# Newton products of the odd heads go to the other half of the partitions and to a bank of their own

## The chip, the cores and the metric

The kernel runs as one program on the 8 cores of one Trainium2 chip. Core c computes rows 128c to 128c+127 of the prompt's output and one of the eight decode streams; every core runs the same instructions on different data, and no core talks to another. The metric is the device time in microseconds of the slowest core. The profile shows one execution on the slowest of its cores, core 1.

## The reference, cut to what matters

One layer of a hybrid encoder: an input projection, RWKV-7 time mixing (8 heads of 64) beside latent attention (8 heads), an output projection, and a squared-ReLU MLP. The part that the change touches is the RWKV-7 recurrence:

```python
def step(S, inp):
    r_t, w_t, k_t, v_t, kk_t, a_t = inp
    sa = jnp.einsum('bhij,bhj->bhi', S, -kk_t)
    S = S * w_t[..., None, :] + sa[..., :, None] * (kk_t * a_t)[..., None, :] + v_t[..., :, None] * k_t[..., None, :]
    return S, jnp.einsum('bhij,bhj->bhi', S, r_t)
```

The kernel computes it in chunks of 64 tokens. Within a chunk the tokens depend on one another through a unit triangular 64x64 matrix per head, and its inverse is needed. The inverse is built by Newton steps, X <- X (2I - A X), each of which needs two products of 64x64 matrices per head and chunk.

## The kernel before, in words

The program has three phases with a barrier between them. Phase one (tensors named `e_`) runs all rows of the prompt up to the core's own, nine tiles: tile 0 of 16 meta rows, tiles 1 to 7 of 128 rows (two chunks each), and the first half of the work of tile 8, the core's own. It carries the recurrent state through tiles 0 to 7. Phase two (`l_`) does the core's own tile and its decode stream of 16 rows: the recurrence, and attention head by head. Phase three (`c_`) does the output projection and the MLP.

No scheduler orders the work. Each engine runs through one list of steps written out by hand (`prefix_iteration`, `late_schedule`), in that order, and waits on semaphores. In iteration i of phase one the list puts the ten Newton products of tile i between the projections of tile i+2 and the preparation of tile i+1: T0, projection, X0, projection, T1, turn_latent and turn_lora, X1, projection, T2, lora_up, X2, projection, T3, decay, X3, projection, T4, through, X4, projection, scan. "T" is the step `newton_t`, the product A X, whose result VectorE takes out of PSUM as F = 2I - A X (L1252). "X" is the step `newton_x`, the product with F, taken out by ScalarE with a copy (L909 is the line of the copy helper, whoever calls it). TensorE waits for T's evacuation before X, and for X's before the next T. Tiles of 16 rows have three levels, those of 128 rows five (`LEVELS`).

One product is 16 matrix products of 64x64 (8 heads, 2 chunks), each of which the trace shows as two float32 passes, so 32 loads and 32 matmuls on L631. Chunk 0 lies on partitions 0 to 63 and chunk 1 on 64 to 127; before the change the result of a chunk goes to the same half as its operands, so two of the four 64x64 quadrants of the array are used. `gram` (L613) and `through` (L745) use all four.

All PSUM results of these steps share a ring of banks, four in phase one and three in phase two, where the fourth holds the attention output. A filling waits, before its first matmul, until the bank's last content has been taken:

```python
q = len(self.number)
if q >= len(self.banks):
    pe.wait_ge(self.S(f"{self.tag}_taken{q % len(self.banks)}"), q // len(self.banks))
```

Names of the prediction: `kn` are attention keys (evacuated at L1309 by VectorE and L909 by ScalarE), `qnT`, `q` and `qT` queries (L798 is the product, L1300 the evacuation of the turned queries), L1173 to L1176 the token shift, L1179 the keys' scaling, L1212 the decay sums, L1122 the latent norm.

Of the kernel before, what the change touches and what calls it, by code (L numbers as in the profile page):

```python
# [10 lines left out]
ALU = mybir.AluOpType  # L11
ACT = mybir.ActivationFunctionType
X = mybir.AxisListType.X
# [182 lines left out]
def out_rows(n, c, g):  # L196

    return rows_of(n, c ^ g if n == P else c)


# [172 lines left out]
def phase_mix(nc, io, K, kept, late):  # L373


    with ExitStack() as ctx:
# [219 lines left out]
        def _(pe):  # L596
# [28 lines left out]
            def both_chunks(u, name, v, n, lhs, rhs):  # L625
                m = min(n, CHUNK)
                bank = J.fill(pe, (u, name, v))
                for h in range(HEADS):
                    for ck in range(chunks_of(u)):
                        C = rows_of(n, ck)  # L630
                        last = pe.matmul(bank[C, CHUNK * h:CHUNK * h + m], lhs[C, h, 0:m], rhs[C, h, 0:m], start=True, stop=True)  # L631
                J.filled(last)

# [10 lines left out]
            for s, u, v in steps:  # L644
# [74 lines left out]
                if s == "newton_t":  # L719
                    if v:  # L720
                        J.wait_taken(pe, (u, "X", v - 1))
                    else:
                        for g in range(2):
                            J.wait_taken(pe, (u, "A", g))
                            J.wait_taken(pe, (u, "XC", g))
                    both_chunks(u, "T", v, n, XA if v else X0, IA)
                if s == "newton_x":
                    J.wait_taken(pe, (u, "T", v))
                    both_chunks(u, "X", v, n, F, XA if v else X0)
# [19 lines left out]
                if s == "scan_z":  # L749
                    if v == 0:  # L750
                        J.wait_taken(pe, (u, "X", LEVELS[n] - 1))
                    before = chunk_no(u, v) + (0 if late else 1)
# [155 lines left out]
        def _(act):  # L908
# [3 lines left out]
            for s, u, v in steps:  # L912
# [86 lines left out]
                if s == "newton_x":  # L999
                    bank, m = J.take(act, (u, "X", v)), min(n, CHUNK)  # L1000
                    J.taken(copy(XA[0:n, :, 0:m], heads(bank[0:n, :])[:, :, 0:m]), (u, "X", v))
                if s == "scan_z":
# [98 lines left out]
        def _(dve):  # L1101
# [25 lines left out]
            for s, u, v in steps:  # L1127
# [122 lines left out]
                if s == "newton_t":  # L1250
                    bank = J.take(dve, (u, "T", v))
                    J.taken(dve.scalar_tensor_tensor(F[0:n, :, 0:m], heads(bank[0:n, :])[:, :, 0:m], -1.0,  # L1252
                                                     twice_c[0:n, 0:m].unsqueeze(1).to_broadcast([n, HEADS, m]),
                                                     ALU.mult, ALU.add), (u, "T", v))
                if s == "scan_sa":
# [661 lines left out]
```

## Time and profile before

| | us |
|---|---|
| median of 3 runs | 880.56 |
| lowest, highest | 876.18, 885.93 |
| the profiled execution | 876.15 |
| its span on core 1, the slowest | 874.4 |
| shortest span of a core | 861.0 |
| TensorE busy | 730.9 (84%) |
| VectorE busy | 486.8 (56%) |
| ScalarE busy | 284.3 (33%) |

Phase one takes the first 468 us, phase two ends at 674, the rest is phase three. From 153 to 373 us iterations of phase one follow each other with a period of 44 us. In a timeline row the first number is the start in us from the span's start, the second the time until the row's last instruction ends; a value in brackets is how long the engine had been idle, and what ended that.

### The profile page before, as it was taken

The numbers are of one execution on the slowest core, as the hardware profiler recorded it, in microseconds if no ns is written. First come the engines' busy times: TensorE is split into PE (matmuls) and PEld (weight loads), VectorE is DVE, ScalarE is ACT, GpSimd is POOL, SyncE is SP. The second block draws the span as 40 slices with busy tenths as digits, with TensorE's granted clock in tenths as the row PEclk, the third lists the DMA queues.
The fourth block names the chain that finished last, engine by engine and source line by source line (L and its number), as shares of the span: only waits on it lengthen the run. The fifth ranks groups of instructions, "written<-read, shape, count | busy, mean of one in ns | idle before, by whom it ended". The sixth has DMA issues, their size and how long they took to land. (4 is left out here: it accounts for less than half of the span.)

```text
span 874.4 us, 19205 instructions; the slowest of 8 cores (861.0 to 874.4 us)
## 1 busy us (share of the span) xinstructions
PE 730.9 (84%) x8259; PEld 579.3 (66%) x8259; DVE 486.8 (56%) x905; ACT 284.3 (33%) x533; POOL 145.4 (17%) x146
## 2 busy tenths in 40 slices
PE   0568989999999999994898879897976739999993
PEld 0245677777777777683666547565744738999993
DVE  3665656676767666645532462344151475886556
ACT  0332223333333323232332222333243414765440
POOL 0003303121212120102000160110100002773000
PEclk9987789999999999997698975587787857999997
DMA  8910101010101011104202400000004952997830
GB/s 219 243 37 9 53 1 54 1 54 2 54 1 54 3 29 49 30 2 131 97 1 81 141 1 2 1 1 2 1 0 120 285 188 80 258 281 248 262 125 27
DMA packets 43305, 70.67 MB, mean 81 GB/s; under 512 B 4066, under 2 KB 33826, under 8 KB 43220
## 3 DMA queue, kind: packets, MB, share of 16 engines
q1 hardware_dynamic: 43220, 69.43, 26.5%
q8 instruction: 66, 1.08, 0.5%
q14 instruction: 19, 0.16, 0.1%
HBM read 63.07 MB, written 1.25 MB: 74 GB/s over the span
## 5 line engine op out<-in xcount | busy, mean ns | idle before, releaser
L631 PEld LDWEIGHTS e_R<-k_work 64*64 64x64 f32 (+1 forms) x2336 | 77.5, 138 | 37.5 <-issue 16.4
L631 PE MATMUL e_R<-k_work 64*64 64x64 f32 (+1 forms) x2336 | 87.8, 225 | 12.2 <-DVE k_work L1252 8.5
L1587 PE MATMUL c_b<-c_xT,c_w_hi 128*128 128x288 f32 x320 | 86.2, 363 | 8.4 <-DVE k_work L1745 6.1
L638 PE MATMUL e_wide<-e_wh,e_hT_hi 128*128 128x480 f32 (+1 forms) x216 | 58.0, 414 | 22.6 <-DVE e_hT_lo L1167 15.9
L1588 PE MATMUL c_b<-c_xT,c_w_lo 128*128 128x144 f32 x320 | 76.6, 239 | 0.0
L1587 PEld LDWEIGHTS c_b<-c_xT,c_w_hi 128*128 128x128 f32 x320 | 65.2, 204 | 8.9 <-DVE c_w_lo L1718 6.4
L909 ACT ACTIVATE k_work<-e_R 128x512 f32<-128x512 f32 (+4 forms) x74 | 38.0, 538 | 87.3 <-PE e_R L631 80.7
L1588 PEld LDWEIGHTS c_b<-c_xT,c_w_lo 128*128 128x128 f32 x320 | 66.2, 207 | 0.0
L1587 PE MATMUL c_b<-c_hid,c_w_hi 128*128 128x288 f32 x256 | 62.6, 340 | 1.7 <-POOL c_hid L1788 1.7
L1788 POOL TENSOR_TENSOR c_hid<-k_work,c_hid 128x144 fp32r<-128x144 f32 x32 | 45.3, 1434 | 102.9 <-ACT c_hid L1677 102.7
L638 PEld LDWEIGHTS e_wide<-e_wh,e_hT_hi 128*128 128x128 f32 (+1 forms) x216 | 39.2, 191 | 32.8 <-issue 18.0
L1588 PE MATMUL c_b<-c_hid,c_w_lo 128*128 128x144 f32 x256 | 58.8, 230 | 0.0
L638 PE MATMUL e_wide<-e_wh,e_hT_lo 128*128 128x480 f32 (+1 forms) x216 | 56.7, 407 | 0.0
L1252 DVE SCALAR_TENSOR_TENSOR k_work<-e_R,k_const 128x512 f32<-128x512 f32 (+1 forms) x38 | 24.9, 656 | 53.4 <-PE e_R L631 53.2
L638 PE MATMUL e_wide<-e_wl,e_hT_hi 128*128 128x480 f32 (+1 forms) x216 | 53.2, 388 | 0.0
L1718 DVE TENSOR_TENSOR c_w_lo<-k_work,c_w_hi 128x2048 fp32r<-128x2048 f32 x18 | 41.3, 2293 | 20.8 <-ACT c_w_hi L1669 20.8
L1587 PEld LDWEIGHTS c_b<-c_hid,c_w_hi 128*128 128x128 f32 x256 | 48.1, 188 | 1.9 <-issue 1.9
L1588 PEld LDWEIGHTS c_b<-c_hid,c_w_lo 128*128 128x128 f32 x256 | 48.9, 191 | 0.0
L638 PEld LDWEIGHTS e_wide<-e_wh,e_hT_lo 128*128 128x128 f32 (+1 forms) x216 | 39.5, 191 | 9.5 <-issue 2.2
L638 PEld LDWEIGHTS e_wide<-e_wl,e_hT_hi 128*128 128x128 f32 (+1 forms) x216 | 37.3, 180 | 7.9
L1669 ACT ACTIVATE c_w_hi<-k_work 128x2048 fp32r<-128x2048 f32 x18 | 34.4, 1911 | 14.3 <-PE c_b L1588 14.0
L1259 DVE COPY k_work<-e_R 64x256 f32<-64x256 f32 (+1 forms) x30 | 12.5, 420 | 35.3 <-PE e_R L764 35.1
(394 smaller groups left out, 1364.4 us busy)
## 6 DMA issues: line engine op xcount, KB each, us to landing
k_work<-w_up SPq DMA_DIRECT2D x8, 1024.0 KB, 6.7
k_work<-w_down SPq DMA_DIRECT2D x8, 1024.0 KB, 5.4
k_work<-w_all SPq DMA_DIRECT2D x3, 1920.0 KB, 15.6
e_own_raw<-w_own SPq DMA_DIRECT2D x4, 1024.0 KB, 6.6
k_ln<-w_up SPq DMA_DIRECT2D x4, 1024.0 KB, 8.6
k_cT<-w_up SPq DMA_DIRECT2D x4, 1024.0 KB, 7.3
k_ln<-w_down SPq DMA_DIRECT2D x4, 1024.0 KB, 5.6
k_cT<-w_down SPq DMA_DIRECT2D x4, 1024.0 KB, 5.6
```

The costliest lines, as they stand in the source:

```text
L631: last = pe.matmul(bank[C, CHUNK * h:CHUNK * h + m], lhs[C, h, 0:m], rhs[C, h, 0:m], start=True, stop=True)
L638: last = pe.matmul(bank[0:rows, 0:cols.stop - cols.start], lhs[:, k, 0:rows], rhs[:, k, cols], start=a == 0 and k == 0, stop=a == 2 and k ...
L909: copy = lambda out, in_, **more: act.activation(out, in_, ACT.Copy, **more)
L1252: J.taken(dve.scalar_tensor_tensor(F[0:n, :, 0:m], heads(bank[0:n, :])[:, :, 0:m], -1.0, twice_c[0:n, 0:m].unsqueeze(1).to_broadcast([n, H ...
L1259: last = dve.tensor_copy(by_pair(SA[R, :])[:, g], by_pair(bank[out_rows(n, v, g), :])[:, g])
L1587: pe.matmul(bank[:, 0:2 * MINE], hi, x_.rearrange("p a n -> p (a n)"), start=first, stop=False, skip_group_check=True)
L1588: return pe.matmul(bank[:, 0:MINE], lo, x_[:, 0, :], start=False, stop=last, skip_group_check=True)
L1669: act.activation(shaped(w_hi[q % SPLIT], q), shaped(raw[q % RAW], q), ACT.Copy).then_inc(S("w_hi"), 1)
L1718: dve.tensor_tensor(shaped(w_lo[q % SPLIT], q), shaped(raw[q % RAW], q), shaped(w_hi[q % SPLIT], q).bitcast(F32), ALU.subtract).then_inc(S ...
L1788: pool.tensor_tensor(hid[:, f, 1, :], act_out[f % 3][:, :], hid[:, f, 0, :].bitcast(F32), ALU.subtract)\
```

## The change

The product of head h and chunk c goes to the half c XOR (h mod 2) of the partitions, and even and odd heads have a bank each. So a product fills two banks of the ring where it filled one, each with half as many columns. The even heads' bank is evacuated in one instruction of 128 partitions by 256 columns, the odd heads' in two of 64 by 256, each of which reads one half of the partitions and writes the other. Each wait for a product becomes a wait for both of its banks. In tiles of 16 rows nothing crosses, but there too a product has two banks and two evacuations.

```diff
+def newton_pieces(n, g):
+
+    if n < P or not g:
+        return [(slice(0, n), slice(0, n))]
+    return [(rows_of(n, c), out_rows(n, c, g)) for c in range(2)]
...
             def both_chunks(u, name, v, n, lhs, rhs):
                 m = min(n, CHUNK)
-                bank = J.fill(pe, (u, name, v))
+                banks, ends = [J.fill(pe, (u, name, v, g)) for g in range(2)], [None, None]
                 for h in range(HEADS):
                     for ck in range(chunks_of(u)):
-                        C = rows_of(n, ck)
-                        last = pe.matmul(bank[C, CHUNK * h:CHUNK * h + m], lhs[C, h, 0:m], rhs[C, h, 0:m], start=True, stop=True)
-                J.filled(last)
+                        C, g, at = rows_of(n, ck), h % 2, CHUNK * (h // 2)
+                        ends[g] = pe.matmul(banks[g][out_rows(n, ck, g), at:at + m], lhs[C, h, 0:m], rhs[C, h, 0:m],
+                                            start=True, stop=True)
+                for g in range(2):
+                    J.filled(ends[g], (u, name, v, g))
...
                 if s == "newton_x":
-                    J.wait_taken(pe, (u, "T", v))
+                    for g in range(2):
+                        J.wait_taken(pe, (u, "T", v, g))
...
                 if s == "newton_x":
-                    bank, m = J.take(act, (u, "X", v)), min(n, CHUNK)
-                    J.taken(copy(XA[0:n, :, 0:m], heads(bank[0:n, :])[:, :, 0:m]), (u, "X", v))
+                    m = min(n, CHUNK)
+                    for g in range(2):
+                        bank = J.take(act, (u, "X", v, g))
+                        for to, src in newton_pieces(n, g):
+                            last = copy(XA[to, g:HEADS:2, 0:m], heads(bank[src, 0:PAIRS * CHUNK])[:, :, 0:m])
+                        J.taken(last, (u, "X", v, g))
...
                 if s == "newton_t":
-                    bank = J.take(dve, (u, "T", v))
-                    J.taken(dve.scalar_tensor_tensor(F[0:n, :, 0:m], heads(bank[0:n, :])[:, :, 0:m], -1.0,
-                                                     twice_c[0:n, 0:m].unsqueeze(1).to_broadcast([n, HEADS, m]),
-                                                     ALU.mult, ALU.add), (u, "T", v))
+                    for g in range(2):
+                        bank = J.take(dve, (u, "T", v, g))
+                        for to, src in newton_pieces(n, g):
+                            rows = to.stop - to.start
+                            last = dve.scalar_tensor_tensor(F[to, g:HEADS:2, 0:m], heads(bank[src, 0:PAIRS * CHUNK])[:, :, 0:m], -1.0,
+                                                            twice_c[to, 0:m].unsqueeze(1).to_broadcast([rows, PAIRS, m]),
+                                                            ALU.mult, ALU.add)
+                        J.taken(last, (u, "T", v, g))
```

VectorE in phase one, from the latent norm through the evacuations of T0 and T1 to the keys' scaling, before and then after (line numbers shift by 16 and more):

```order
L1122 SCALAR_TENSOR_TENSOR k_work<-k_p,k_work,k_kvg 128x256
L1252 SCALAR_TENSOR_TENSOR k_work<-e_R,k_const 128x512
L1173 TENSOR_TENSOR k_work<-k_work,k_p 128x640
L1174 TENSOR_TENSOR k_work<-k_work,k_mu 128x640
L1176 TENSOR_TENSOR k_p<-k_p,k_work 128x640
L1252 SCALAR_TENSOR_TENSOR k_work<-e_R,k_const 128x512
L1179 TENSOR_TENSOR k_work<-k_p,k_kk 128x512
```

```order
L1138 SCALAR_TENSOR_TENSOR k_work<-k_p,k_work,k_kvg 128x256
L1271 SCALAR_TENSOR_TENSOR k_work<-e_R,k_const 128x4x64
L1271 SCALAR_TENSOR_TENSOR k_work<-e_R,k_const 64x4x64 x2
L1189 TENSOR_TENSOR k_work<-k_work,k_p 128x640
L1190 TENSOR_TENSOR k_work<-k_work,k_mu 128x640
L1192 TENSOR_TENSOR k_p<-k_p,k_work 128x640
L1271 SCALAR_TENSOR_TENSOR k_work<-e_R,k_const 128x4x64
L1271 SCALAR_TENSOR_TENSOR k_work<-e_R,k_const 64x4x64 x2
L1195 TENSOR_TENSOR k_work<-k_p,k_kk 128x512
```

Each evacuation of T has become three instructions at the same place; nothing else has moved.

TensorE in phase two, around T4 and X4 of the core's own tile, with the bank (l_R0 to l_R2) that each fills; L600 with l_PT0 turns the decode stream's queries, qT0 and qT1. Before:

```order
L600 MATMUL l_R0<-k_const,l_PT0 96x16 x4
L600 MATMUL l_R1<-k_const,l_PT0 96x16 x4
L631 MATMUL l_R2<-k_work 64x64 x16
L745 MATMUL l_ZY<-k_p,k_work 64x64 x16
L745 MATMUL l_ZY<-k_p,l_QP 64x64 x16
L631 MATMUL l_R0<-k_work 64x64 x16
L600 MATMUL l_R1<-k_const,l_lg 128x128
```

And after:

```order
L607 MATMUL l_R2<-k_const,l_PT0 96x16 x4
L607 MATMUL l_R0<-k_const,l_PT0 96x16 x4
L638 MATMUL l_R1<-k_work 64x64 x2
L638 MATMUL l_R2<-k_work 64x64 x2
...
L756 MATMUL l_ZY<-k_p,k_work 64x64 x16
L756 MATMUL l_ZY<-k_p,l_QP 64x64 x16
L638 MATMUL l_R0<-k_work 64x64 x2
L638 MATMUL l_R1<-k_work 64x64 x2
...
L607 MATMUL l_R2<-k_const,l_lg 128x128
```

T4 had a bank (l_R2) whose last content was older than the turned queries; now it also fills l_R2 right after qT0 did.

TensorE in phase two, from T1 to T2 of the own tile; L600 turns the normed queries (qnT), L798 is the query product, L822 the keys kn. Before:

```order
L822 MATMUL l_R0<-k_cT,k_ln 128x512 x2
L631 MATMUL l_R1<-k_work 64x64 x16
L600 MATMUL l_R2<-k_const,l_PT1 128x128 x3
L798 MATMUL l_R0<-l_w_qb,l_PT1 128x384 x3
L798 MATMUL l_R1<-l_w_qb,l_PT1 128x384 x3
L631 MATMUL l_R2<-k_work 64x64 x16
L822 MATMUL l_R0<-k_cT,k_ln 128x512 x2
L822 MATMUL l_R1<-k_cT,k_ln 128x16 x2
L631 MATMUL l_R2<-k_work 64x64 x16
```

And after:

```order
L834 MATMUL l_R2<-k_cT,k_ln 128x512 x2
L638 MATMUL l_R0<-k_work 64x64 x2
L638 MATMUL l_R1<-k_work 64x64 x2
...
L607 MATMUL l_R2<-k_const,l_PT1 128x128 x3
L810 MATMUL l_R0<-l_w_qb,l_PT1 128x384 x3
L810 MATMUL l_R1<-l_w_qb,l_PT1 128x384 x3
L638 MATMUL l_R2<-k_work 64x64 x2
L638 MATMUL l_R0<-k_work 64x64 x2
...
L834 MATMUL l_R1<-k_cT,k_ln 128x512 x2
L834 MATMUL l_R2<-k_cT,k_ln 128x16 x2
L638 MATMUL l_R0<-k_work 64x64 x2
```

The turned qnT now fills the bank that kn's first block has just filled, and T2, which fills l_R0 and l_R1, the one that kn's second block has.

## Rows read from the trace of the kernel before

**Rows 1.** The page, costliest groups: line, engine, op, count | busy, mean ns

```profile
L631 PE MATMUL e_R<-k_work 64*64 64x64 f32 (+1 forms) x2336 | 87.8, 225 | 12.2 <-DVE k_work L1252 8.5
```

**Rows 2.** Stretches, TensorE: from:to, length, busy (count), granted clock, DMA share, GB/s

```profile
197.00:241.00 44.00, 42.81 (x691) 1.00 0.09 28
491.00:511.00 20.00, 19.00 (x254) 0.99 0.15 49
517.00:571.00 54.00, 47.09 (x330) 0.50 0.00 1
```

**Rows 3.** Timeline, weight loads of a Newton product, of through, of a gram

```profile
291.39 1.01 PEld L631 LDWEIGHTS e_R<-k_work 64*64 64x64 f32 x32 [0.34 <-issue]
...
292.26 0.60 PEld L745 LDWEIGHTS e_ZY<-e_p,k_work 64*64 64x64 f32 x32
...
308.40 1.49 PEld L613 LDWEIGHTS e_R<-k_work 64*64 64x64 f32 x96 [0.17 <-issue]
```

**Rows 4.** Timeline, evacuations: ScalarE whole, halves, 128x256; VectorE halves

```profile
294.81 0.60 ACT L909 ACTIVATE k_work<-e_R 128x512 f32<-128x512 f32 x1 [2.66 <-PE e_R L631]
...
297.37 0.78 ACT L909 ACTIVATE k_work<-e_ZY 64x256 f32<-64x256 f32 x2 [1.96 <-PE e_ZY L621]
...
299.48 0.85 DVE L1259 COPY k_work<-e_R 64x256 f32<-64x256 f32 x2 [0.83 <-PE e_R L764]
...
321.47 0.37 ACT L909 ACTIVATE k_cT<-e_R 128x256 f32<-128x256 f32 x1
```

**Rows 5.** Timeline of iteration 2, T0 (at 180.66) to T2

```profile
183.35 0.83 DVE L1173 TENSOR_TENSOR k_work<-k_work,k_p 128x640 f32<-128x640 f32 x1 [0.46 <-DMA k_work<-scratch_carry]
...
187.88 0.69 DVE L1252 SCALAR_TENSOR_TENSOR k_work<-e_R,k_const 128x512 f32<-128x512 f32 x1
...
190.74 0.86 ACT L909 ACTIVATE k_work<-e_R 64x256 f32<-64x256 f32 x2
...
191.83 1.15 PE L631 MATMUL e_R<-k_work 64*64 64x64 f32 x32
```

**Rows 6.** Timeline of iteration 2, T3 to X4

```profile
197.85 1.15 PE L631 MATMUL e_R<-k_work 64*64 64x64 f32 x32
...
200.16 0.69 DVE L1212 TENSOR_TENSOR k_work<-e_R,k_work 128x512 f32<-128x512 f32 x1 [0.42 <-PE e_R L698]
...
205.25 0.69 DVE L1252 SCALAR_TENSOR_TENSOR k_work<-e_R,k_const 128x512 f32<-128x512 f32 x1
...
206.00 1.15 PE L631 MATMUL e_R<-k_work 64*64 64x64 f32 x32 [0.62 <-DVE k_work L1252]
```

**Rows 7.** Timeline, X0 of iteration 6 and X1 of iteration 7

```profile
360.52 1.15 PE L631 MATMUL e_R<-k_work 64*64 64x64 f32 x32 [1.26 <-DVE k_work L1252]
...
417.47 1.98 PE L631 MATMUL e_R<-k_work 64*64 64x64 f32 x32 [2.15 <-DVE k_work L1252]
```

**Rows 8.** Timeline of phase two, own tile: keys and queries, T2, T4, X4

```profile
486.60 1.38 DVE L1309 COPY l_kT<-l_R 64x512 f32<-64x512 f32 x2
...
488.12 5.66 PE L798 MATMUL l_R<-l_w_qb,l_PT 128*128 128x384 f32 x12 [0.84 <-DVE l_kT L1309]
...
496.81 1.20 ACT L909 ACTIVATE l_kT<-l_R 64x512 f32<-64x512 f32 x2 [1.31 <-PE l_R L822]
...
497.05 1.01 PEld L631 LDWEIGHTS l_R<-k_work 64*64 64x64 f32 x32
...
514.06 1.09 PE L631 MATMUL l_R<-k_work 64*64 64x64 f32 x30
...
517.82 0.34 DVE L1300 COPY l_qTs<-l_R 96x64 f32<-96x64 f32 x2
...
518.81 1.97 PE L631 MATMUL l_R<-k_work 64*64 64x64 f32 x32 [1.94 <-DVE k_work L1252]
```

**Rows 9.** Timeline of phase two, decode stream: key block 1 evacuated, T2

```profile
610.44 1.20 ACT L909 ACTIVATE l_kT<-l_R 64x512 f32<-64x512 f32 x2 [3.59 <-PE l_R L822]
...
610.69 0.56 PE L631 MATMUL l_R<-k_work 16*16 16x16 f32 x16
```

More of the change, by code:

```diff
@@ L720, in _ @@
                     if v:
-                        J.wait_taken(pe, (u, "X", v - 1))
+                        for g in range(2):
+                            J.wait_taken(pe, (u, "X", v - 1, g))
                     else:
@@ L750, in _ @@
                     if v == 0:
-                        J.wait_taken(pe, (u, "X", LEVELS[n] - 1))
+                        for g in range(2):
+                            J.wait_taken(pe, (u, "X", LEVELS[n] - 1, g))
                     before = chunk_no(u, v) + (0 if late else 1)
@@ L999, in _ @@
                 if s == "newton_x":
-                    bank, m = J.take(act, (u, "X", v)), min(n, CHUNK)
-                    J.taken(copy(XA[0:n, :, 0:m], heads(bank[0:n, :])[:, :, 0:m]), (u, "X", v))
+                    m = min(n, CHUNK)
+                    for g in range(2):
+                        bank = J.take(act, (u, "X", v, g))
+                        for to, src in newton_pieces(n, g):
+                            last = copy(XA[to, g:HEADS:2, 0:m], heads(bank[src, 0:PAIRS * CHUNK])[:, :, 0:m])
+                        J.taken(last, (u, "X", v, g))
                 if s == "scan_z":
@@ L1250, in _ @@
                 if s == "newton_t":
-                    bank = J.take(dve, (u, "T", v))
-                    J.taken(dve.scalar_tensor_tensor(F[0:n, :, 0:m], heads(bank[0:n, :])[:, :, 0:m], -1.0,
-                                                     twice_c[0:n, 0:m].unsqueeze(1).to_broadcast([n, HEADS, m]),
-                                                     ALU.mult, ALU.add), (u, "T", v))
+                    for g in range(2):
+                        bank = J.take(dve, (u, "T", v, g))
[5 more added lines that the diff above has]
+                        J.taken(last, (u, "T", v, g))
                 if s == "scan_sa":
```

## The prediction

> **What bounds the kernel now.** I read the page first: L631, the Newton products, is TensorE's costliest group of phase one, 2336 matmuls with 87.8 us busy [rows 1]. Then the stretches: in one whole iteration TensorE is busy for 42.81 of 44.00 us at the full granted clock (1.00, 2.4 GHz), so phase one looks bound by TensorE, and each microsecond cut from it looks like a gain [rows 2]. The third view, the timeline, is what that sum has to be checked against. Each product is followed by an evacuation and by one more step on TensorE, and the next product waits for the evacuation. Where that other step is long (a projection, some 1.9 us) the evacuation is hidden; where it is short, or where VectorE or ScalarE come late from other work, there is nearly no slack: X4 already waits 0.62 us for VectorE [rows 6], X0 of iteration 6 waits 1.26 [rows 7], and T2 of iteration 2 starts at 191.83, 0.23 after X1's evacuation has ended (190.74 + 0.86) [rows 5]. So two chains run side by side at almost the same length, and the change shortens one and lengthens the other.
>
> **What a product costs TensorE.** 32 loads in two quadrants take 1.01 us, and in the stretches that follow the next step starts 1.08 after the product. `through` issues 32 loads over the quadrants in exactly the order that the changed product will have, in 0.60; a gram issues 96 in 1.49, 0.50 for 32 [rows 3]. I take 0.60, the row with the same order, so **-0.48 us** per product; bounds 0.50 and 1.08. The Trainium skill, TensorEngine Tiling (Array Packing), Theoretical Speedup, gives up to a factor of two when a small matrix goes from two quadrants to four; by it a product would take 0.54, and the sum below would be about 1.7 us lower, since TensorE counts in some 28 places of phase one. The row stands 0.06 above it, and I go by the row. Wide products: (2336 - 96 of tile 0) / 32 = 70 in phase one, and 10 in the own tile.
>
> **What an evacuation costs.** T's takes VectorE 0.69 [rows 5]. Two 64x256 pieces take it 0.85 [rows 4], and 128x256 falls between half of that, 0.42, and, where the start overlaps, about 0.35. So 1.20 to 1.28; I take 1.20: **+0.52**. X's takes ScalarE 0.60; now 0.37 (128x256) and 0.78 (two halves) [rows 4], 1.15, less some overlap: 1.10, **+0.50**. The odd heads' pieces can't start much before the even ones are through, since both banks fill in the same 0.60 us. Bounds: +0.59 and +0.55 above; below, 0, if the pieces fully overlapped, which the 0.85 for two speaks against.
>
> **Phase one, link by link.** The ring of four banks adds no wait: what the second bank waits for has been taken by the same engine before something that is waited for anyway.
>
> - *Iterations 1 to 4, T0 to T2.* VectorE starts the shift at 183.35, just released by a DMA [rows 5], and is occupied until T1's evacuation at 187.88. So TensorE's gain in T0, X0 and T1 is not collected. T1's evacuation is 0.52 longer; the scaling that follows it has less of GpSimd beside it, which gives back some 0.2; then come four ScalarE instructions and X1's evacuation, 0.50 longer; the slack of 0.23 goes off. T2: **+0.6**.
> - *T2 to T3.* Two products, long steps behind both, slack everywhere: **-0.96**.
> - *T3 to X4.* Before, L1212 starts at T3 + 2.31, and from there VectorE has no gap until T4's evacuation, 5.09 later; X4 follows 0.75 after its start [rows 6]. After: T3's evacuation starts 0.48 earlier and ends at T3 + 0.72 + 1.20, so L1212 at + 1.9, T4's evacuation at + 7.0, X4 at + 8.2. Before it is 206.00 - 197.85 = 8.15. **+0.1**, for three products cut.
> - *X4 to the scan.* The projection covers it: **-0.48**.
>
> Together -0.75 in each of four iterations, -3.0. Iterations 5 and 6 have their shift undisturbed, but X0 waits for VectorE, +0.52; X0 to T1 gives -0.48, T1 to T2 about 0, then as above: -1.3 in 5. In 6 VectorE has no layer norm between T3 and T4, so that T3 to X4 gives -0.7 instead of +0.1, and the sum is -2.0. Iteration 7: T0, X0 and T1 hide behind a DMA; X1, at 417.47, waits for VectorE 2.15 [rows 7], T1's and X1's evacuations give +1.0, T2 and X2 at half clock -0.75 each, T3 and X3 -0.48 each, and T4 and X4, whose evacuations nothing covers, +0.2: -1.3. Tile 0, with two evacuations of 16 rows for one: +0.3. **Phase one: -7.3.**
>
> **Phase two, the core's own tile.** Here there are three banks, and the second bank of a product is a new wait.
>
> - qnT now fills the bank of the first key block, which VectorE takes only at 486.60 + 1.38 = 487.98 [rows 8]. The query product waited for that moment too, but its queries were already turned; now the turning and a 384-column copy come after it, an estimate of 1.1 from the 0.60 for 512 columns. **+1.1**, and what T0 to T1 gained is lost, since the queries wait for a DMA.
> - T2 needs the bank of the second key block, whose evacuation starts at 496.81 and takes 1.20, while T2 started at 497.05 [rows 8]. Its start moves with X1 by -0.48: **+0.5**.
> - X2 behind the evacuation of turned queries, X3 behind VectorE, the step behind X3 earlier: **-0.2** in all.
> - T4 started at 514.06. It now needs the bank of the decode stream's first turned queries, which VectorE takes at 517.82 [rows 8], behind a long token shift. TensorE waits at T4, and behind T4 stand the two `through` products, which ran in that gap before. T4 at 518.0, three groups of 32 loads at half clock, 1.2 each, X4 at 521.6 instead of 518.81: +2.8, less 0.1 for X4 and its evacuation. I take half clock because 517 to 571 shows 0.50 [rows 2]; at full clock it would be +1.0. **+2.7.**
>
> Sum **+4.1**.
>
> **Phase two, the decode stream.** Products of 16x16 gain nothing (one quadrant). Their evacuations are two instead of one, +0.2 at some four waits; score 3 waits for the values' bank, the gram of the queries for X1's; T2 at 610.69 now needs the second key block, whose 1.20 begins at 610.44 [rows 9]: +1.0; less what overlaps. **+2.2.** Phase three is unchanged and starts at a barrier.
>
> **Sum:** -7.3 + 4.1 + 2.2 = **-1.0**: 876.15 becomes 875.1. The median of the runs stands 4.4 above the profiled execution; with the same distance, **879.5 us**. Own range of this case: with the longer evacuations and the half clock a little longer, +8; with 0.50 for a product and T4 at full clock, -7; so 872 to 888.
>
> **Rivals.**
>
> 1. *TensorE's time is the time.* If the evacuations were covered everywhere, 80 products x 0.48 = 38.4 us less, and 841. The 97% busy share speaks for it [rows 2]; the waits of 0.62 and 1.26 that stand already speak against it [rows 6, 7], and it decides only if the slack in each of the links above were over 1 us. Chance 0.12.
> 2. *Slower by the clock.* From 491 to 511 TensorE is busy for 19.00 of 20.00 us at 0.99; from 517 on, after a wait of 1.94 at X4, it goes on at 0.50 although it is busy for 47.09 of 54 us [rows 2, 8]. The change puts about 1 us waits before the query product, T2, X2 and T3, all ahead of or in the first of these stretches. If they bring the clock down there, up to 19 us of work takes twice as long: 879.5 + 18 = 897. It decides once those waits add up to what stood at 515 to 519. The skill's page TensorE: Matmul & The Clock Gate, What's actually happening, says that the throttled level is the default and activity releases it; by that rule, alone, this rival is the likely one. No row shows the change's waits to be enough, and phase one, with gaps below 1.3 us, kept 1.00. Chance 0.20.
> 3. *The four quadrants don't run together.* Then a product stays at 1.08, only the longer evacuations and the waits for banks remain, +1.2 in each of seven iterations and +8.6 in phase two: 896. The 0.60 of `through` in the same order speaks against it [rows 3]. Chance 0.06.
>
> The forecast has 0.62. A measurement of this kernel can't tell less than about 1% from no change, 8.8 us. Faster by more: rival 1 and a tail of the forecast, 0.17. Slower by more: rivals 2 (mostly) and 3 and a tail, 0.25. Within: 0.58. The range takes in rivals 2 and 3 and the tails on both sides, and leaves out rival 1: 864 to 896.
>
> **What the profile after would show.** Step by step: 32 loads of a product in about 0.60 and its two evacuations in 1.2 and 1.1; VectorE's idle time before T's evacuation down, TensorE's waits for VectorE and ScalarE at the products up from some 0.5 us to 2 to 3 in an iteration; a period of about 43.3 us instead of 44 in iterations 1 to 4; T4 of the own tile directly behind the copy of the decode stream's queries, some 4 us late against the start of phase two. Wrong it would be if the period fell by 2 us or more (the slack was larger, or the pieces overlap), if 491 to 511 showed a lower clock, or if T4 did not wait.

## The result: 2% slower, and the profile after

| | before | after |
|---|---|---|
| median, us | 880.53 (4 runs) | 898.31 (4 runs) |
| lowest, highest | 876.18, 885.93 | 896.17, 900.0 |
| ratio, 95% interval | | 1.020 (1.015 to 1.026) |
| profiled execution; its span | 876.15; 874.4 | 897.6; 895.8 |
| TensorE busy | 730.9 | 712.6 |
| VectorE busy | 486.8 | 509.8 |
| ScalarE busy | 284.3 | 306.7 |

The prediction said 879.5, with a range up to 896: wrong, 18.8 us too fast. Core 1 is the slowest in both profiled executions. In some executions of any kernel the cores of a die run at a lower clock and end later: all ratios leave these out and the medians do not, which matters for one run below, the chosen places with the own bank (median 875.7 with them, 870.6 without).

The page after, the groups that answer to [rows 1] (line, engine, operation, count | busy, mean ns | idle time ahead of them and what ended it):

```profile
L921 ACT ACTIVATE k_work<-e_R 64x256 f32<-64x256 f32 (+5 forms) x147 | 57.1, 403 | 86.9 <-PE e_R L638 79.0
L638 PE MATMUL e_R<-k_work 64*64 64x64 f32 (+1 forms) x2336 | 55.8, 232 | 35.5 <-DVE k_work L1271 23.5
L1271 DVE SCALAR_TENSOR_TENSOR k_work<-e_R,k_const 64x256 f32<-64x256 f32 (+2 forms) x111 | 45.3, 410 | 41.2 <-PE e_R L638 38.7
```

The products take 32 us less of TensorE in phase one (87.8 before), and TensorE waits 23 us more ahead of them (12.2 before, 35.5 now). So the products did become shorter as intended; the time is lost around them.

**Where.** Between the starts of a few steps, mean over the eight cores of each execution:

| stretch | before | after | difference | predicted |
|---|---|---|---|---|
| start to T0 of iteration 1 | 132.2 | 134.1 | +1.9 | +0.3 |
| T0 of iteration 1 to T0 of 7 | 264.7 | 271.2 | +6.5 | -6.3 |
| to T0 of the own tile in phase two | 78.3 | 79.8 | +1.5 | -1.3 |
| to T0 of the decode stream | 112.0 | 118.6 | +6.6 | +4.1 |
| to phase three | 81.8 | 86.1 | +4.3 | +2.2 |

The first row is no more than executions differ by: in six runs below whose phase one is as before, it lies between 131.9 and 135.1. Phase three takes 200.1 and 200.2 us on core 1 (874.4 - 674.26, 895.8 - 695.61).

**Iteration 2, T0 to T2.** Timeline after, answering to [rows 5]:

```profile
182.88 1.31 DVE L1271 SCALAR_TENSOR_TENSOR k_work<-e_R,k_const 128x256 f32<-128x256 f32 x3
...
183.95 1.28 POOL L1385 TENSOR_TENSOR k_work<-k_work,k_p 128x512 f32<-128x512 f32 x1 [8.63 <-DMA k_work<-scratch_carry]
...
184.22 1.69 DVE L1189 TENSOR_TENSOR k_work<-k_work,k_p 128x640 f32<-128x640 f32 x1
...
189.47 1.30 DVE L1271 SCALAR_TENSOR_TENSOR k_work<-e_R,k_const 128x256 f32<-128x256 f32 x3
...
192.73 1.44 ACT L921 ACTIVATE k_work<-e_R 64x256 f32<-64x256 f32 x4
...
194.24 0.59 PEld L638 LDWEIGHTS e_R<-k_work 64*64 64x64 f32 x32 [1.10 <-ACT k_work L921]
```

T0's evacuation ends at 184.19 and only then can the shift begin, here at 184.22. Its first instruction takes 1.69 us where it took 0.83 in [rows 5]. GpSimd (POOL) does its own part of the shift beside it, released by the same DMA. Before, VectorE came first:

```profile
183.39 1.91 POOL L1365 TENSOR_TENSOR k_work<-k_work,k_p 128x512 f32<-128x512 f32 x1 [8.76 <-DMA k_work<-scratch_carry]
```

There VectorE started 0.04 us ahead of GpSimd, and took 0.83 to GpSimd's 1.91. Now GpSimd starts 0.27 us ahead, and takes 1.28 to VectorE's 1.69. T1's evacuation starts 8.14 after T0 (181.33) where it started 7.22 after it. T2's loads come 12.91 after T0; before T2 came 11.17 after it. That is +1.7, against the +0.6 predicted.

**T3 to X4.** Timeline after, answering to [rows 6]:

```profile
199.35 0.69 PE L638 MATMUL e_R<-k_work 64*64 64x64 f32 x32
...
201.42 0.69 DVE L1228 TENSOR_TENSOR k_work<-e_R,k_work 128x512 f32<-128x512 f32 x1
...
206.52 1.31 DVE L1271 SCALAR_TENSOR_TENSOR k_work<-e_R,k_const 128x256 f32<-128x256 f32 x3
...
207.94 0.69 PE L638 MATMUL e_R<-k_work 64*64 64x64 f32 x32 [1.92 <-DVE k_work L1271]
```

X4 waits 1.92 us for VectorE (0.62 before). L1228 starts at T3 + 2.07, X4 at T3 + 8.59; predicted + 1.9 and + 8.2, before 8.15.

**The clock.** Stretches of iterations 1 and 2 after (from:to, length, busy of TensorE, of its loads, VectorE, ScalarE, GpSimd, then the granted clock, the DMA share and GB/s):

```profile
155.00:162.00 7.00, 4.65 (x117) 3.93 (x116) 6.51 (x18) 3.15 (x7) 1.30 (x1) 0.99 0.01 2
162.00:166.00 4.00, 4.00 (x42) 3.17 (x42) 3.96 (x5) 1.14 (x3) 0.00 (x0) 0.59 0.00 0
166.00:172.00 6.00, 6.00 (x85) 5.05 (x85) 2.42 (x6) 1.85 (x4) 0.00 (x0) 1.00 0.01 3
181.00:208.00 27.00, 21.31 (x386) 15.35 (x386) 21.98 (x53) 10.12 (x24) 6.67 (x5) 1.00 0.07 22
208.00:212.00 4.00, 4.00 (x64) 3.32 (x64) 3.96 (x5) 1.91 (x5) 0.00 (x0) 1.00 0.02 4
```

Timeline, the projection behind X4 in the two iterations:

```profile
163.02 3.01 PE L647 MATMUL e_wide<-e_wh,e_hT_hi 128*128 128x480 f32 x8
...
208.56 2.00 PE L647 MATMUL e_wide<-e_wh,e_hT_hi 128*128 128x480 f32 x8
```

In iteration 1 TensorE is busy for 4.65 of 7 us up to X4, and from 162 to 166 the clock is 0.59, near the lower of its two levels (1.2 of 2.4 GHz). From X4 to the next T0 it takes 19.37 us; in iteration 2, at full clock, 17.93. On core 1 iterations 1, 3 and 5 show some 19.4, iterations 2, 4 and 6 17.8 to 18.1. The same happens behind X1 in iterations 1 and 3, where X1 to T2 takes 4.09 and 3.75 instead of 3.36. Before, every stretch of 4 us from 137 to 357 is at 1.00. Other cores drop in other iterations: behind X1, behind X4 or both. No row tells why one iteration drops and the next, with the same waits from T3 to X4, does not.

**Phase two, the own tile.** Timeline after, answering to [rows 8]:

```profile
496.25 0.15 DVE L1136 TENSOR_SCALAR k_work<-k_work 128x1 f32<-128x1 f32 x1 [8.33 <-DMA l_mu_own<-mu_own]
...
498.25 1.38 DVE L1329 COPY l_kT<-l_R 64x512 f32<-64x512 f32 x2
...
499.78 0.88 PE L607 MATMUL l_R<-k_const,l_PT 128*128 128x128 f32 x3 [7.22 <-DVE l_kT L1329]
...
501.23 6.77 PE L810 MATMUL l_R<-l_w_qb,l_PT 128*128 128x384 f32 x12 [0.58 <-ACT l_PT L921]
...
511.94 0.69 PE L638 MATMUL l_R<-k_work 64*64 64x64 f32 x32 [1.03 <-ACT l_kT L921]
...
514.84 0.69 PE L638 MATMUL l_R<-k_work 64*64 64x64 f32 x32 [1.06 <-DVE l_qT L1320]
...
516.84 1.13 PE L638 MATMUL l_R<-k_work 64*64 64x64 f32 x32 [1.30 <-ACT k_work L921]
...
518.70 6.48 PE L810 MATMUL l_R<-l_w_qb,l_PT 128*16 128x384 f32 x12 [0.30 <-ACT l_PT L921]
...
536.32 1.14 PE L638 MATMUL l_R<-k_work 64*64 64x64 f32 x32 [4.04 <-DVE l_qTs L1320]
...
538.90 1.12 PE L638 MATMUL l_R<-k_work 64*64 64x64 f32 x32
```

Stretches of it:

```profile
495.00:499.00 4.00, 0.00 (x0) 0.00 (x0) 2.49 (x10) 0.00 (x0) 0.00 (x0) 0.67 1.02 214
499.00:507.00 8.00, 6.64 (x13) 3.72 (x14) 4.38 (x7) 0.98 (x2) 0.00 (x0) 0.53 0.73 182
507.00:515.00 8.00, 5.92 (x93) 3.65 (x95) 2.60 (x7) 3.32 (x8) 2.36 (x4) 1.00 0.01 2
515.00:524.00 9.00, 7.40 (x76) 3.01 (x72) 4.00 (x13) 1.83 (x5) 0.00 (x0) 0.62 0.00 1
524.00:529.00 5.00, 4.96 (x81) 2.60 (x82) 1.13 (x3) 1.62 (x4) 2.93 (x5) 1.00 0.01 3
```

The waits for banks stand where they were forecast: the turning of qnT behind the first key block, T2 behind the second (1.03), X2 behind the turned queries (1.06), T4 behind the decode stream's queries (4.04). The wait of 7.22 ahead of qnT isn't all the bank's: on core 1 VectorE itself had waited for a DMA (8.33). On the five cores where no DMA holds it up, the wait is 2.9 us, and T1 to the query product takes 4.7 instead of 3.0.

The clock is low from 499 to 507 and from 515 to 524, in both of which lies a query product. The first isn't new on this core. [rows 2] begins at 491, and just ahead of it the kernel before had:

```profile
485.00:491.00 6.00, 3.49 (x11) 2.01 (x9) 5.71 (x12) 0.49 (x1) 0.00 (x0) 0.74 0.85 200
```

Its own query product took 5.66 [rows 8], and 5.5 to 5.8 on three of the eight cores, each of which had waited for that DMA; on the other five it took 4.1. In the change it takes 5.6 to 6.8 on all eight, and the second query product, 4.04 on every core before, takes 6.3 to 6.5 on three. From the start of each query product to the product behind it, in the mean of the cores, the two lose 1.3 and 0.9 us: 2.2 of the own tile's 6.6.

### The profile page after: what moved, and what is told of

Its sections match the earlier page's. It is cut to its first block and busy times, and to the rows that moved or that the text cites. A ratio compares the mean times of both kernels' runs of the same rounds, so it can differ in the third digit from the quotient of the medians.

```text
span 895.8 us, 19470 instructions; the slowest of 8 cores (881.2 to 895.8 us)
## 1 busy us (share of the span) xinstructions
PE 712.6 (80%) x8259; PEld 554.9 (62%) x8259; DVE 509.8 (57%) x991; ACT 306.7 (34%) x619; POOL 144.9 (16%) x146
## 3 DMA queue, kind: packets, MB, share of 16 engines
q8 instruction: 66, 1.08, 0.5%
## 5 line engine op out<-in xcount | busy, mean ns | idle before, releaser
L921 ACT ACTIVATE k_work<-e_R 64x256 f32<-64x256 f32 (+5 forms) x147 | 57.1, 403 | 86.9 <-PE e_R L638 79.0
L638 PEld LDWEIGHTS e_R<-k_work 64*64 64x64 f32 (+1 forms) x2336 | 46.3, 141 | 61.7 <-issue 24.3
L638 PE MATMUL e_R<-k_work 64*64 64x64 f32 (+1 forms) x2336 | 55.8, 232 | 35.5 <-DVE k_work L1271 23.5
L647 PE MATMUL e_wide<-e_wh,e_hT_hi 128*128 128x480 f32 (+1 forms) x216 | 63.8, 446 | 23.1 <-DVE e_hT_lo L1183 16.2
L1271 DVE SCALAR_TENSOR_TENSOR k_work<-e_R,k_const 64x256 f32<-64x256 f32 (+2 forms) x111 | 45.3, 410 | 41.2 <-PE e_R L638 38.7
L1607 PE MATMUL c_b<-c_hid,c_w_hi 128*128 128x288 f32 x256 | 65.7, 352 | 1.8 <-POOL c_hid L1808 1.8
L647 PEld LDWEIGHTS e_wide<-e_wh,e_hT_hi 128*128 128x128 f32 (+1 forms) x216 | 43.6, 212 | 34.3 <-issue 18.3
L1607 PEld LDWEIGHTS c_b<-c_hid,c_w_hi 128*128 128x128 f32 x256 | 50.2, 196 | 1.9 <-issue 1.9
L1608 PEld LDWEIGHTS c_b<-c_hid,c_w_lo 128*128 128x128 f32 x256 | 51.0, 199 | 0.0
L607 PE MATMUL e_R<-k_const,k_work 128*128 128x128 f32 (+3 forms) x117 | 19.0, 291 | 17.7 <-ACT k_work L972 14.4
```

The costliest lines, as they stand in the source:

```text
L607: last = pe.transpose(out, src, ident[0:n, 0:n])
L638: ends[g] = pe.matmul(banks[g][out_rows(n, ck, g), at:at + m], lhs[C, h, 0:m], rhs[C, h, 0:m], start=True, stop=True)
L647: last = pe.matmul(bank[0:rows, 0:cols.stop - cols.start], lhs[:, k, 0:rows], rhs[:, k, cols], start=a == 0 and k == 0, stop=a == 2 and k ...
L921: copy = lambda out, in_, **more: act.activation(out, in_, ACT.Copy, **more)
L1271: last = dve.scalar_tensor_tensor(F[to, g:HEADS:2, 0:m], heads(bank[src, 0:PAIRS * CHUNK])[:, :, 0:m], -1.0, twice_c[to, 0:m].unsqueeze(1) ...
L1607: pe.matmul(bank[:, 0:2 * MINE], hi, x_.rearrange("p a n -> p (a n)"), start=first, stop=False, skip_group_check=True)
```

## The experiments

Three theories. **A**: the evacuations, longer by a third instruction each, set the time. **E**: the gaps on TensorE lower its clock. **W**: in phase two the waits for a bank of the ring of three. Against them stand my own terms.

In all these kernels one function says for each product how it is done: "one" is as before, "cross" as in the change, "straight" two banks without crossing, "uncrossed" crosses and is taken out in whole pieces, "private" crosses with the odd heads on the fourth bank, which is idle until the first values of the attention. Diffs show what it returns; `late` is phase two. Each ratio is to the kernel before, run on the same chip.

| run | us | ratio (95%) |
|---|---|---|
| the change | 898.3 | 1.020 (1.015 to 1.026) |
| phase one only | 886.3 | 1.009 (1.006 to 1.012) |
| phase two only | 889.7 | 1.012 (1.008 to 1.017) |
| phase two, own tile, own bank | 881.8 | 1.003 (1.000 to 1.005) |
| phase one, straight | 879.1 | 1.001 (0.998 to 1.004) |
| phase one, whole pieces | 864.3 | 0.983 (0.975 to 0.990) |
| phase one, T2, X2, X4 | 872.4 | 0.991 (0.987 to 0.994) |
| phase one, kept busy | 881.5 | 1.003 (0.9995 to 1.007) |
| phase one, X products only | 874.3 | 0.995 (0.991 to 0.999) |
| phase two, one gap filled | 888.7 | 1.011 (1.005 to 1.016) |
| phase two, T4 on its own bank | 888.5 | 1.010 (1.006 to 1.015) |
| phase two, decode stream as before | 890.5 | 1.011 (1.005 to 1.017) |
| phase one, chosen places | 869.4 | 0.988 (0.984 to 0.992) |
| phase two, five gaps filled | 886.5 | 1.006 (1.002 to 1.010) |
| chosen places and own bank | 875.7 | 0.989 (0.982 to 0.996) |

### Each phase by itself

```diff
+def newton_mode(u, kind, v, late):
+    return "one" if late else "cross"
```

> The change in phase one only; phase two keeps one bank per product and its own half. Theory A (the longer evacuations lengthen phase one, and phase two loses by its own waits for banks and by the clock): what the profiled execution lost by the end of phase one stays, -1.6 + 6.5 + 3.7 = 8.6 us, and phase two's 12.7 are gone: 880.5 + 8.6 = 889. Theory B (phase two loses because phase one hands over later or disturbed, by its own waits hardly at all): 895 to 898, as the whole change. Theory C (my prediction's sum for phase one, -7.3, was right and the trace's loss before phase two came from elsewhere): 873.

```diff
+    return "cross" if late else "one"
```

> The change in phase two only. Theory A: phase two alone loses what it lost in the whole change, 12.7 us: 893, with T4 of the own tile waiting about 4 us for the bank of the turned queries and the granted clock at 0.5 from the query product on. Theory B: phase two is as before but for a few us: 880 to 885. My prediction's own terms for phase two, 4.1 + 2.2, would give 887.

+0.9% and +1.2%, together the +2.0% of the whole. Phase one alone costs about 8 us where I had predicted a gain of 7 (theory C of the first expectation falls), and phase two alone about 11, without anything from phase one (theory B falls). The two losses add up.

### Two banks, with and without the third instruction

```diff
+    return "one" if late else "straight"
```

> Phase one only: two banks per product, even and odd heads, but nothing crosses: TensorE keeps its 1.1 us for a product and each evacuation is two instructions of 128 partitions by 256 columns (some 0.85 us for VectorE's, 0.75 for ScalarE's) instead of one of 0.69 or 0.60. Theory A (VectorE and ScalarE are on the path in about six of ten evacuations): +0.15 us in six places of seven iterations, 6 us: 886 to 887. Theory D (the waits for a second bank in phase one's ring cost, not the evacuations): the same as the run with the crossing in phase one, 889 or more. If TensorE's time alone counted: 880.5.

+0.1%, not to be told from nothing: 6 us were too many. The page of this kernel:

```profile
L940 ACT ACTIVATE k_work<-e_R 128x256 f32<-128x256 f32 (+5 forms) x112 | 40.2, 411 | 84.8 <-PE e_R L658 78.2
L1290 DVE SCALAR_TENSOR_TENSOR k_work<-e_R,k_const 128x256 f32<-128x256 f32 (+1 forms) x76 | 27.4, 401 | 52.1 <-PE e_R L658 51.9
```

These means mix shapes. In the change, with the shapes of the T evacuations of tiles 1 to 7 kept apart:

```profile
L1271 DVE SCALAR_TENSOR_TENSOR k_work<-e_R,k_const 64x256 f32<-64x256 f32 x70 | 29.5, 422 | 1.6
L1271 DVE SCALAR_TENSOR_TENSOR k_work<-e_R,k_const 128x256 f32<-128x256 f32 x35 | 14.8, 422 | 35.2 <-PE e_R L638 34.2
```

A piece of 64 partitions by 256 columns takes VectorE 0.422 us, and so does one of 128; ScalarE's take 0.379 and 0.381. **Half the partitions cost as much as all of them**; an evacuation in three pieces costs half as much again as one in two. The Trainium skill, DVE: scalar operands, raw-bit mode, write accounting and state across instructions, in its opening paragraph, says that one VectorE instruction works on all 128 partitions in lockstep; the trace agrees, 0.422 us for either.

```diff
+    return "one" if late else "uncrossed"
```

> Phase one only, products in four quadrants and two banks as in the change, but the odd heads' bank is taken out in one instruction of 128 partitions instead of two of 64: the odd heads' results stay in the wrong half of the partitions, so the un-crossing is left out of the computation. TensorE's product takes 0.6 us as in the change, VectorE's evacuation some 0.75 instead of 1.31, ScalarE's 0.66 instead of 1.18. Theory A (what phase one lost hangs on the third instruction of each evacuation): three to four products per iteration have cover and give 0.48 each, the rest is lost to waits, so 880.5 - 7 x 1.5 = 870. Theory E (the gaps that the shorter products leave lower TensorE's clock, whatever the evacuations take): the gain goes, 878 to 884.

-1.7%, 864.3: 22 us below the run with the third piece. That is more than theory A forecast. So the shorter product is worth a lot, and the un-crossing is what the change pays with. Part of that price is paid through the clock: here X4 to the next T0 takes 17.9 to 18.2 us in iterations 1 to 5 on every core, where the run with the third piece shows up to 20.9. T0 of iteration 1 to T0 of 7 takes 253.6 us here (mean of the cores) instead of 264.7 before. The page:

```profile
L658 PE MATMUL e_R<-k_work 64*64 64x64 f32 (+1 forms) x2336 | 54.8, 230 | 20.5 <-DVE k_work L1290 14.6
```

TensorE waits 20.5 us ahead of its products instead of 35.5. This kernel leaves the un-crossing out, so it is no candidate; it is the price tag of the third piece, clock included.

### VectorE's part and ScalarE's

```diff
+    return "cross" if kind == "X" and not late and size(u) == P else "one"
```

> Phase one only, tiles 1 to 7: only the X products cross and have two banks, T products as before. VectorE's list is then exactly as before. Theory A1 (VectorE's longer evacuations, on both sides of the token shift and from T3 to T4, make the loss; ScalarE has cover in X0, X2, X3 and X4): X2 and X4 give 0.48 each, X1 costs 0.3: -0.6 x 7, 876. Theory A2 (ScalarE's 0.5 us weigh as much as VectorE's): 883 to 885.

-0.5%, 874.3: A1, with the forecast 2 us off. Crossing X alone wins a little, and crossing T as well turns that into a loss of 8 us: the loss comes with VectorE's longer evacuations. What hangs on them is both their length and the clock: with X alone X4 to the next T0 never takes more than 18.1 us. T0 to T0 over six iterations is 260.6 us, 4.1 less than before.

### The clock in phase one

```diff
     both_chunks(u, "X", v, ...)   # v == 4, phase one
+        keep_busy(banks, 2 if u < 6 else 1)   # IA x IA, into X4's banks, before the wait for T4
...
     bank = J.fill(pe, (u, "cT"))
+    keep_busy([bank, bank], 1, straight=True)
```

> The change in phase one only, as in the first run (886.3 us), and TensorE is given two pieces of work that nobody uses where it waited: one product in the old two quadrants (1.0 us) ahead of the turning of the latents, between T1 and X1, and two products in four quadrants (0.6 us each; one in iterations 6 and 7) ahead of X4. They use only banks that are free. Theory E (waits bring the clock to a half behind X1 and X4 in every second iteration, 0.75 and 1.45 us each time): the clock stays at 1.00 from iteration 1 to 6 and 5 to 6 us come back: 880 to 881. Theory A (only the longer evacuations cost): 886, or more, as the added work is in the way.

1.003 instead of 1.009: more work on TensorE makes the kernel faster. A stretch of iteration 1, and X4 with the projection behind it:

```profile
155.00:165.00 10.00, 8.58 (x220) 6.99 (x218) 9.50 (x22) 4.30 (x10) 1.30 (x1) 1.00 0.01 3
```

```profile
162.41 0.69 PE L670 MATMUL e_R<-k_work 64*64 64x64 f32 x32 [1.02 <-DVE k_work L1309]
163.04 2.02 PE L678 MATMUL e_wide<-e_wh,e_hT_hi 128*128 128x480 f32 x8
```

The projection takes 2.02 us, no longer 3.01, and in iteration 1 X4 to T0 takes 17.9 to 18.0 on all eight cores, where five of them showed 19.4 to 20.7 without the added work. T0 of 1 to T0 of 7 goes from 268.9 to 265.8, mean of the cores. On the profiled core one iteration still dropped (20.2 us from X4 to T0), so "1.00 throughout" was wrong. By the times 5 to 6 of phase one's 8 us come back, by the timelines 3; theory A alone can't explain a gain from added work. The two intervals just touch, so the size is less sure than the sign.

### Where the products have cover

```diff
+    return "cross" if not late and size(u) == P and kind + str(v) in ("T2", "X2", "X4") else "one"
```

> The change only at T2, X2 and X4 of tiles 1 to 7 in phase one, where the next product has a long step of TensorE ahead of it; all other products as before. Theory A: 3 x 0.48 = 1.4 us in each of six iterations and a little less in the seventh, nothing lost: 871. Theory E (gaps lower the clock, or VectorE's chain from T3 to X4 takes up the gain): 877 to 881.

0.991: 8 us, and the timeline shows it link by link: T2 to X2 2.54 instead of 2.99, X2 to T3 2.54 instead of 3.02, X4 to T0 17.95 instead of 18.4, nothing longer from T3 to X4.

### Phase two: banks, waits, clock

```diff
+    return "one" if not late or u != OWN else "private"
```

> Crossing in the core's own tile of phase two only, and there the odd heads' bank is the fourth one, which is idle until the attention output needs it; so the even heads fill the ring as the products did before and no filling waits for a bank that it did not wait for. The decode stream is as before. Theory A1 (the waits for banks of the ring, and the clock that follows them, make phase two's loss): 880 to 883, T4 no later than before against the start of phase two, and the clock near 1.0 until about T4. Theory A2 (the longer evacuations alone make it): 889 to 893, close to the run with the ring of three.

1.003 instead of 1.012. The decode stream is as before here, so some 4 of those 8 us aren't the ring's. The own tile alone compares: 114.1 us in the mean, against 118.6 with the ring and 112.0 before (110.4 to 113.4 in the runs that leave it as it was). A2 falls: with the longer evacuations all in place, 4.5 of 6.6 us are gone. Timeline of core 7, both query products, T4 and X4:

```profile
482.03 4.11 PE L829 MATMUL l_R<-l_w_qb,l_PT 128*128 128x384 f32 x12 [0.84 <-DVE l_kT L1348]
...
495.43 4.04 PE L829 MATMUL l_R<-l_w_qb,l_PT 128*16 128x384 f32 x12 [0.30 <-ACT l_PT L940]
...
506.30 0.69 PE L658 MATMUL l_R<-k_work 64*64 64x64 f32 x32
...
511.77 1.14 PE L658 MATMUL l_R<-k_work 64*64 64x64 f32 x32 [3.27 <-DVE k_work L1290]
```

On this core both query products run at full clock. But that holds for two of the eight cores only: the first takes 5.6 to 6.9 us on the other six, the second 5.5 to 5.7 on five. So of A1 the waits hold and the clock doesn't: from its start to the next product a query product takes 5.68 and 4.99 in the mean of the cores, against 6.09 and 4.94 with the ring. The own bank gives back the waits as waits, some 4 us, and the 2 us that stay are about what the two query products lose against before (4.62 and 3.97).

```diff
+    if not late: return "one"
+    return "private" if (u, kind, v) == (OWN, "T", 4) else "cross"
```

> The change in phase two only, but the odd heads of the own tile's T4 fill the idle fourth bank, so that T4 doesn't wait for the turned queries of the decode stream. By my prediction's term for T4, 2.7 us come back: 887. By the trace of the second run, where T4 came 3.9 us late but X4 only 1.7, 1.7 come back and not more: 888. If the ring's waits are all that phase two loses by, T4's is the longest of them and more comes back: 885.

1.010, 1.2 us less than with the ring, which the intervals can't tell from none. T4 no longer waits, and most of its wait of 4.04 us has moved to X4:

```profile
522.71 0.69 PE L660 MATMUL l_R<-k_work 64*64 64x64 f32 x32
...
528.12 1.13 PE L660 MATMUL l_R<-k_work 64*64 64x64 f32 x32 [3.79 <-DVE k_work L1292]
```

X3 to X4 takes 12.5 us instead of 13.8, so the longest wait costs 1.3: VectorE stands in the decode stream's token shift either way, and X4 can't start before it is through. The own tile as a whole isn't shorter in this execution (118.9 in the mean, 118.6 with the ring).

```diff
+    # TensorE, ahead of the turning of the own tile's queries
+    2 x 32 matmuls IA x IA into small[3]
```

> The change in phase two only, as in the second run (889.7 us), and TensorE is given two products in the old two quadrants that nobody uses (1.0 us each), on the idle fourth bank, where it waits for VectorE ahead of the turning of the own tile's normed queries. Theory E (that wait brings the clock to a half for the query products of both streams, 2.3 us each, and for what stands behind): the query product takes 4.1 us instead of 6.4 and 4 to 6 us come back: 884 to 886. Theory W (the waits for banks cost by themselves, the clock in phase two is low for other reasons): 889 to 891.

The own query product took 4.14 us, as E says, but the decode stream's then took 6.69, and the time is 888.7: W by its number, though the clock had only fallen one step later (on six of the eight cores). So every gap was filled:

```diff
+    filler = {("queries", None): 2, ("newton_t", 2): 1, ("newton_x", 2): 1, ("newton_t", 3): 1, ("newton_t", 4): 2}
```

> The change in phase two only, and TensorE is given work that nobody uses, on the idle fourth bank, ahead of each place where the own tile waits: two products in the old two quadrants (1.0 us each) ahead of the turned queries and of T4, one each ahead of T2, X2 and T3. Theory E (phase two loses through the clock: both query products and what follows at a half): the clock stays at 1.00 to behind the second query product, which takes 4.0 us instead of 6.3, and 4 to 6 us of the 9 come back: 884 to 886. Theory W (the waits for banks cost as waits, the clock follows but changes no end): 888 to 891.

```profile
495.41 4.14 PE L835 MATMUL l_R<-l_w_qb,l_PT 128*128 128x384 f32 x12 [0.58 <-ACT l_PT L946]
...
509.67 4.04 PE L835 MATMUL l_R<-l_w_qb,l_PT 128*16 128x384 f32 x12 [0.31 <-ACT l_PT L946]
```

Both at full clock, on all eight cores, and 1.006 instead of 1.012. Over the cores the own tile takes 114.3 us instead of 118.6. Of these 4.3 us the query products give 3.0 and the stretch behind X4 1.2. The links to T2, to X2 and to T4, in which the ring's waits stand, are as long as without the added work (4.01, 2.90 and 11.21). The intervals of the two runs overlap; the sign rests on the timelines of all eight cores (113.1 to 117.6 against 117.1 to 120.9).

So two different things each give back some 4 of 6.6 us: the own bank takes the waits away and leaves the clock about where it was, the added work leaves the waits and brings the clock back, beyond what it was before, when three cores had a slow query product. Neither is the whole, and E and W both hold. What the two would give together was not run.

```diff
+    return "cross" if late and u == OWN else "one"
```

> The change in phase two, own tile only; the decode stream's products have one bank again, as before. The mean over the cores of the second run puts 3.8 us of its loss behind T0 of the decode stream. Theory W (two banks and two evacuations per product of 16 rows cost there): 3.8 us come back, 886. Theory H (that stretch is longer because of what the own tile leaves behind): 889 to 890. My prediction had 2.2 for it: 887.5.

Not settled by its time, 890.5. The stretch from T0 of the decode stream to phase three did go from 85.6 to 81.8, the 3.8 of theory W, but the own tile took 121.4 instead of 118.6 in this execution. That tile varies: the second query product was slow on seven of the eight cores (6.2 in the mean instead of 4.9), and between T1 and X1, where VectorE waits for a DMA on some cores, the link takes 8.7 to 16.1 us in the cores of the runs with the ring. The 3.8 us I take as shown by the timelines, not by the time.

### A version that beats both

```diff
+    if late or size(u) < P: return "one"
+    places = {"T2", "X2", "X4"} | ({"X0"} if u in (5, 6) else {"T3", "X3"} if u == 7 else set())
+    return "cross" if kind + str(v) in places else "one"
```

> Phase one only, the change at chosen products of tiles 1 to 7: T2, X2 and X4 of all, X0 also of tiles 5 and 6 (where the token shift is not disturbed), T3 and X3 also of tile 7 (where no layer norm stands between T3 and T4). Theory A, from the trace: the 8 us that T2, X2 and X4 gave, 0.45 more in each of two iterations and 1.0 in the seventh: 880 - 8 - 2 = 870. Rival: X0's longer evacuation and the waits in iteration 7 take that back: 872 to 873, as with T2, X2 and X4 alone.

869.4, 1.2% faster than before (0.8 to 1.6%) and 29 us faster than the change. That it beats T2, X2 and X4 alone isn't shown, since the intervals overlap.

> The chosen places of phase one (869.4 us when run alone) and in phase two the crossing in the own tile with the odd heads on the idle fourth bank (881.8 us alone, 0.3% over the kernel before). If parts add up, 869.4 + 2.3 = 872. If the own bank's 2.3 us was the luck of its runs, 869 to 870.

This kernel adds "private" for the own tile. Ratio 0.989 (0.982 to 0.996), on two executions of 870.4 and 870.7: nothing gained by it over the chosen places. Whether it loses, the interval leaves open.

## Why the prediction was wrong, by its own steps

- **What a product costs TensorE: right.** 32 loads in 0.56 to 0.59 us, the next step 0.62 behind the start; predicted 0.60. Rival 3 is out. The factor is 1.08 / 0.62 = 1.74. The factor of up to two of the Trainium skill, TensorEngine Tiling (Array Packing), Theoretical Speedup, wasn't reached; the row of `through` was the better guide.
- **What an evacuation costs: a little short.** VectorE 1.31 for 1.20, ScalarE 1.18 for 1.10. I took an overlap between pieces that they don't have: three times 0.422 is 1.27. The bound above, 1.28, was passed too.
- **T0 to T2: the largest miss of the links.** Over iterations 1 to 6 and the mean of the cores it lost 7.6 us where my terms add up to 2.5. Predicted for one iteration +0.6. On core 1 iteration 2 lost 1.7 and iteration 4 lost 1.1, at full clock. The step that failed is "is occupied until T1's evacuation, so TensorE's gain is not collected": I let the shift start at its DMA, but T0's evacuation now ends after the DMA has landed, so that GpSimd's part of the shift starts ahead of VectorE's, whose first instruction takes 1.69 instead of 0.83. Iteration 5, undisturbed, lost 0.75 where I had 0.
- **T2 to T3: right at full clock.** -0.91 to -0.94 on core 1, but -0.59 in iteration 3, behind a fall of the clock. The run with T2, X2 and X4 shows that it holds by itself.
- **T3 to X4: right in mechanism, short in size.** +0.44 for +0.1, as two evacuations took 0.1 longer each and VectorE has no gap; in iteration 6 -0.22 for -0.7.
- **X4 to the scan: right where the clock stood**, -0.48 and -0.47 in iterations 2 and 4 on core 1; +1.0 in 1, 3 and 5, and +0.3 in 6.
- **The clock in phase one: the step that was missing.** I dismissed it with "phase one, with gaps below 1.3 us, kept 1.00", which took the gaps of before for those of after; the same text forecast waits of 2 to 3 us in an iteration. Against the same links at full clock, X1 to T3 and X4 to the next T0 took 7.5 us more over iterations 1 to 6, in the mean of the cores: more than half of the 12.8 by which the row from T0 of 1 to T0 of 7 missed.
- **Phase two, own tile: the waits right, the clock left out.** qnT, T2 and T4 waited as forecast. I had put most of the price on T4 (2.7); X3 to X4 is 1.7 us longer than before in the run with phase two alone, and taking that wait away brought 1.3. Of the 6.6 us lost there, the query products lose 2.4, which I had as rival 2; the other 4.1 are as much as I had forecast for the whole, though not by the same terms. The rows I went by hid something: [rows 2] starts at 491, behind the low clock of 485 to 491. And the fall that rival 2 puts behind the wait of 1.94 at X4 had come ahead of it: L631 at 514.06 takes 1.09, but `through` behind it already ran in a stretch at 0.52 (515 to 518).
- **Phase two, decode stream: 3.8 to 4.3 for 2.2.** The extra pieces and waits are there; which of them is the larger I didn't take apart.
- **Rival 2** (897, chance 0.20) came nearest, and its mechanism is there from 499 on. But 897 is not its doing alone, and where it began (the query product, on three cores) the kernel before has it too: its 18 us were meant for phase two, where the whole loss is 11; the rest was lost in phase one by the third pieces and by the clock. What the Trainium skill, TensorE: Matmul & The Clock Gate, What's actually happening, says, that the throttled state is the default and activity lifts it, fits the runs with filled gaps, where added work brought the time down. I should have given it phase one as well, and more than 0.20.
- **Rival 1** (841) is out: of 32 us less of TensorE's work in phase one, 23 came back as waits ahead of the products.
- **Rival 3**, out by the 0.62, was also added up too low: 880.5 + 8.4 + 8.6 is 897.5 and not 896.

## What to carry to other kernels

Where two engines hand one chain to and fro, a microsecond moved from the one to the other is a gain only at the links where the other has cover; make the edit at those links alone (T2, X2 and X4 in phase one: -0.9%, all products of phase one: +0.9%). Count an evacuation by its instructions, not by its partitions. And where a shorter step leaves TensorE waiting, read the granted clock behind each wait, as the work that follows may take half as long again. Look at more cores than the profiled one before a clock is made the cause: in the run with the own bank the profiled core had its query products at full clock, and six of the eight did not.

## What the runs showed of the hardware

- An evacuation of 64 partitions by 256 columns costs VectorE what one of 128 by 256 does, 0.422 us, and ScalarE 0.379 and 0.381 us.
- Work that nobody uses, put where TensorE waits, made two kernels faster against the same kernels without it: 1.009 to 1.003, and 1.012 to 1.006.
- The clock fell after a stretch of 7 us with TensorE busy for 4.65, with no single wait above 1.92 us at the products, and in the next iteration, with the same waits from T3 to X4, it did not fall.
- VectorE's 128x640 tensor_tensor took 0.83 us where it started 0.04 us ahead of GpSimd's 128x512 one (which took 1.91), and 1.69 where it started 0.27 us behind it (which took 1.28).
